# First stage in pieces and passes, reordered stage borders, a later spread of scales

## What was changed

At the start x comes in two halves of its columns and the first weight tile in two halves, in the order x left, tile left, tile right, x right. A tiny ScalarE copy behind the constants' arrival now precedes the first real one. The first quarter's high part is written by ScalarE and the second's by VectorE. `ffn0` runs its two first tiles by passes (`starting`), with the turns of quarters 2 and 3 between them, and the parameters come in two pieces (88 columns first). The memory rows' squares and turns move one step later.

At the borders quarters 0 and 1 are turned one unit earlier, VectorE writes the first low part ahead of the last addition, and the next stage begins with passes of high-part products, with the fourth quarter's turn between them (`opening`, `opening_by_feature`, `queries_decays`). For `ain` the second tile's split moves ahead of the low parts of quarters 2 and 3. In `in2` the spread of the scales stands between two later tiles, and the result banks of `bin` and `in2` move.

```diff
@@ -413,8 +414,12 @@
             for tb in range(TB):
-                sp.dma_start(X[:, tb, :], d["x"][tb * P:(tb + 1) * P, :]).then_inc(S["x_loaded"], 16)
-            for n in range(n_tiles):
+                sp.dma_start(X[:, tb, 0:512], d["x"][tb * P:(tb + 1) * P, 0:512]).then_inc(S["x_loaded"], 16)
+            sp.dma_start(RAW[:, 0, 0:TILE // 2], d["tiles"][0, :, 0:TILE // 2]).then_inc(S["w_first"], 16)
+            sp.dma_start(RAW[:, 0, TILE // 2:], d["tiles"][0, :, TILE // 2:]).then_inc(w_loaded[0], 16)
+            for tb in range(TB):
+                sp.dma_start(X[:, tb, 512:], d["x"][tb * P:(tb + 1) * P, 512:]).then_inc(S["x_right"], 16)
+            for n in range(1, n_tiles):
                 if n >= RING:
                 w = width(n)
@@ -507,10 +512,9 @@
-                for u in (0, 1):
-                    turned_hi(name, u)
-                for u in (2, 3):
-                    turned_hi(name, u)
+                if name != "ffn0":
+                    for u in range(4):
+                        turned_hi(name, u)
                 w_hi(n0 + 2)
                     first()
@@ -532,32 +536,50 @@
             act.dma_start(CON[:, 0:P], d["consts"][:, 0:P]).then_inc(S["con_loaded"], 16)
-            act.dma_start(PAR[:, :], d["params"]).then_inc(S["par_loaded"], 16)
-            w_hi(0)
+            act.dma_start(PAR[:, 0:GAINS], d["params"][:, 0:GAINS]).then_inc(S["par_loaded"], 16)
+            act.wait_ge(S["con_loaded"], 16)
+            nc.scalar.activation(TINY, con("ident", 0, 2), ACT.Copy)
+            act.wait_ge(S["par_loaded"], 16)
+            act.wait_ge(S["xt_ps"], 1)
+            for k in range(4):
+                last = nc.scalar.activation(XH[:, k, 0:P], bank(0)[:, k * P:(k + 1) * P], ACT.Copy, scale=gain("ffn0", k))
+            last.then_inc(S["hi_ready"], 2)
+            act.wait_ge(S["w_first"], 16)
+            nc.scalar.activation(WH[:, 0, 0:TILE // 2], RAW[:, 0, 0:TILE // 2], ACT.Copy).then_inc(S["w_first_hi"], 1)
+            act.wait_ge(w_loaded[0], 16)
+            nc.scalar.activation(WH[:, 0, TILE // 2:], RAW[:, 0, TILE // 2:], ACT.Copy).then_inc(S["w_hi"], 1)
+            turned_hi("ffn0", 2)
+            turned_hi("ffn0", 3)
             w_hi(1)
-            act.wait_ge(S["par_loaded"], 16)
             def x_squares():
+                act.dma_start(MEMT, d["mem"].rearrange("(b p) n -> p b n", p=P)).then_inc(S["mem_loaded"], 16)
                 act.dma_start(CON[:, P:], d["consts"][:, P:]).then_inc(S["con_loaded"], 16)
-                act.dma_start(MEMT, d["mem"].rearrange("(b p) n -> p b n", p=P)).then_inc(S["mem_loaded"], 16)
+                act.dma_start(PAR[:, GAINS:], d["params"][:, GAINS:]).then_inc(S["par_loaded"], 16)
                 act.wait_ge(S["x_loaded"], 32)
+                act.wait_ge(S["x_right"], 32)
                 squares(X, MSV)
                 deviation("ffn0")
-                act.wait_ge(S["mem_loaded"], 16)
-                squares(MEMT, MS1)
-                nc.scalar.activation(MS1, MS1, ACT.Sqrt, bias=EPS, scale=1.0 / D).then_inc(S["norm_sd"], 1)
+
+            def mem_squares(s):
+
+                if s == 1:
+                    act.wait_ge(S["mem_loaded"], 16)
+                    squares(MEMT, MS1)
+                    nc.scalar.activation(MS1, MS1, ACT.Sqrt, bias=EPS, scale=1.0 / D).then_inc(S["norm_sd"], 1)
-                if 2 <= s < 6:
-                    p = s - 2
+                if 3 <= s < 7:
+                    p = s - 3
                     act.wait_ge(S["memt_ps"], p + 1)
-            ffn(0, "ffn0", x_squares, mem_turned)
+            ffn(0, "ffn0", x_squares, mem_turned, mem_squares)
+            act.wait_ge(S["par_loaded"], 32)
             for u in range(4):
@@ -917,7 +939,7 @@
             act.wait_ge(S["tile_used"], n0 + 1)
-            nc.scalar.activation(QM[:, :, :], pairs(bank(5)), ACT.Copy).then_inc(S["qm_ready"], 1)
+            nc.scalar.activation(QM[:, :, :], PS[:, 5:7, 0:SEQ], ACT.Copy).then_inc(S["qm_ready"], 1)
             w_hi(n0 + 3)
             def nope_out(j):
@@ -1239,15 +1261,16 @@
-                for u in range(4):
+                for u in range(3):
                     add_ffn(prev, u)
                 turned_lo(name, 0)
+                add_ffn(prev, 3)
                 turned_lo(name, 1)
-                if name.startswith("ffn"):
+                if name.startswith("ffn") or name == "ain":
                     w_lo(tile0[name] + 1)
                 turned_lo(name, 3)
-                if not name.startswith("ffn"):
+                if name in ("bin", "in2"):
                     w_lo(tile0[name] + 1)
             def add_pairs(prev, u):
@@ -1261,37 +1284,44 @@
-                for u in range(4):
+                for u in range(3):
                     add_pairs(prev, u)
                 turned_lo(name, 0)
+                add_pairs(prev, 3)
                 turned_lo(name, 1)
-                if name.startswith("ffn"):
-                    w_lo(tile0[name] + 1)
+                w_lo(tile0[name] + 1)
                 turned_lo(name, 2)
                 turned_lo(name, 3)
-                if not name.startswith("ffn"):
-                    w_lo(tile0[name] + 1)
-            w_lo(0)
-            w_lo(1)
-            dve.wait_ge(S["par_loaded"], 16)
-
-            def mem_normed():
-                inverse("ffn0")
-                dve.wait_ge(S["norm_sd"], 2)
-                link(nc.vector.reciprocal(MS2, MS1))
-                for tb in range(TB):
-                    nc.vector.tensor_scalar(MEMT[:, tb, :], MEMT[:, tb, :], MS2[:, tb:tb + 1], None, ALU.mult).then_inc(S["memn_ready"], 1)
+            def mem_normed(s):
+                if s == 1:
+                    dve.wait_ge(S["norm_sd"], 2)
+                    link(nc.vector.reciprocal(MS2, MS1))
+                    for tb in range(TB):
+                        nc.vector.tensor_scalar(MEMT[:, tb, :], MEMT[:, tb, :], MS2[:, tb:tb + 1], None,
+                                                ALU.mult).then_inc(S["memn_ready"], 1)
             def ffn0_start():
-                for u in range(4):
-                    turned_lo("ffn0", u)
-
-            ffn(0, "ffn0", ffn0_start, mem_normed)
+
+                dve.wait_ge(S["par_loaded"], 16)
+                dve.wait_ge(S["xt_ps"], 2)
+                for k in range(4):
+                    last = nc.vector.tensor_scalar(XH[:, k, P:], bank(2)[:, k * P:(k + 1) * P], gain("ffn0", k), None, ALU.mult)
+                last.then_inc(S["x_first_hi"], 1)
+                dve.wait_ge(S["x_first_hi"], 1)
+                turned_lo("ffn0", 0)
+                turned_lo("ffn0", 1)
+                w_lo(0)
+                turned_lo("ffn0", 2)
+                turned_lo("ffn0", 3)
+                w_lo(1)
+
+            ffn(0, "ffn0", ffn0_start, lambda: inverse("ffn0"), mem_normed)
+            dve.wait_ge(S["par_loaded"], 32)
             after_ffn("ffn0", "ain")
             w_lo(n0 + 2)
@@ -1718,9 +1748,9 @@
-            def scaled_part(t, b, dst, sem):
+            def scaled_part(t, src, dst, sem):
                 dve.wait_ge(S["tile_used"], n0 + t + 1)
-                nc.vector.tensor_tensor(dst, pairs(bank(b)), over(RS[:, :], 2), ALU.mult).then_inc(sem, 1)
+                nc.vector.tensor_tensor(dst, src, over(RS[:, :], 2), ALU.mult).then_inc(sem, 1)
             order = {t: k for k, t in enumerate(taps)}
@@ -1769,8 +1799,8 @@
             link(nc.vector.tensor_tensor(RS2, RS[:, :], RS[:, :], ALU.mult))
-            scaled_part(0, 0, CA_, S["part_in"])
-            scaled_part(1, 1, CG_, S["part_in"])
+            scaled_part(0, PS[:, 6:8, SEQ:], CA_, S["part_in"])
+            scaled_part(1, pairs(bank(1)), CG_, S["part_in"])
             dve.wait_ge(S["mix_act"], 1)
             nc.vector.tensor_tensor(CC_[:, :, 30:30 + SEQ], CA_, CG_, ALU.mult).then_inc(S["conf_in"], 1)
@@ -1876,7 +1906,7 @@
                 if name == "ffn0":
-                    pe.wait_ge(S["x_loaded"], 32)
+                    pe.wait_ge(S["x_loaded" if half == 0 else "x_right"], 32)
                 else:
                 for k in range(4):
@@ -1917,6 +1947,28 @@
                 return last.then_inc(S["tile_used"], 1)
+
+            def opening_by_feature(name, n, outs):
+
+                v = 4 * version[name]
+                tile_ready(n)
+                for g in range(2):
+                    pe.wait_ge(S["hi_ready"], v + 2 * g + 2)
+                    for f in range(2):
+                        for part in (WH, WL):
+                            for k in range(4):
+                                at = (4 * g + k) * CW + f * P
+                                nc.tensor.matmul(outs[f], part[:, n % RING, at:at + P], XH[:, 4 * g + k, :],
+                                                 start=g == 0 and k == 0 and part is WH, stop=False, skip_group_check=True)
+                        if g == 0 and f == 0:
+                            turn(name, 3)
+                    pe.wait_ge(S["act_ready"], v + 2 * g + 2)
```

(136 more changed lines are left out.)

## The program it belongs to

```python
def rms_norm(x, g):
    xf = x.astype(jnp.float32)
    y = xf * lax.rsqrt(jnp.mean(xf * xf, axis=-1, keepdims=True) + EPS)
    return (y * g.astype(jnp.float32)).astype(x.dtype)

def swiglu(x, w_gu, w_down):
    gate, up = jnp.split(x @ w_gu, 2, axis=-1)
    return (jax.nn.silu(gate) * up) @ w_down

x = x + 0.5 * swiglu(rms_norm(x, ffn1_norm[l]), ffn1_w_gu[l], ffn1_w_down[l])
h = rms_norm(x, mix_norm[l]) @ a_w_in[i]          # ain; bin and in2 start in the same way
```

## Baseline

| | before |
|---|---|
| median of 3 runs | 1389.31 us (1388.78 to 1389.33) |
| profiled execution, its own time | 1389.41 us |
| its span | 1387.6 us |
| PE busy | 1339.8 us (97%) |
| DVE busy | 769.4 us (55%) |
| ACT busy | 695.6 us (50%) |
| chain that ended last | PE 91%, DVE 5%, ACT 2%, issue 1%, DMA 1% |

### Profiler output for the unedited kernel

One profiled execution on the slowest core, in us unless ns is written; L12 is line 12 of the kernel. 1 busy time (PEld: TensorE's weight loads), 2 busy tenths in 40 slices (PEclk: granted clock), 3 DMA queues, 4 the chain that ended last, 5 costly groups with the idle time before them and its releaser, 6 DMA issues.

```text
span 1387.6 us, 17374 instructions
## 1 busy us (share of the span) xinstructions
PE 1339.8 (97%) x7310; PEld 1122.1 (81%) x7310; DVE 769.4 (55%) x974; ACT 695.6 (50%) x938; POOL 5.1 (0%) x12
## 2 busy tenths in 40 slices
PE   6999999999979999999999999999999999999998
PEld 5888888889868888888787887788888897788887
DVE  4544447775446555464453456465444798655553
ACT  6444448763535444465443456364444667644442
POOL 0000000000000000000000000000000000000000
PEclk9999999999989999999999999999999999999999
DMA  7555545432117555545344532365555343455551
GB/s 279 203 182 183 189 145 185 149 122 93 62 37 282 196 194 182 184 177 185 124 179 152 192 128 94 122 228 182 184 190 195 133 148 122 155 198 192 181 183 61
DMA packets 34398, 228.10 MB, mean 164 GB/s; under 512 B 3664, under 2 KB 5968, under 8 KB 7824
## 3 DMA queue, kind: packets, MB, share of 16 engines
q1 hardware_dynamic: 32352, 218.30, 44.2%
q0 software_dynamic: 976, 6.03, 1.1%
q10 hardware_dynamic: 992, 2.66, 0.6%
HBM read 224.87 MB, written 2.10 MB: 164 GB/s over the span
## 4 chain that ended last, share of the span: by engine, by line
PE 91%; DVE 5%; ACT 2%; issue 1%; DMA 1%; SPq 0%; DVEq 0%; ACTq 0%
PE ps L1936 26%; PE ps L1938 25%; PE ps L1937 25%; PE ps L1873 7%; PE ps L1968 2%; PE ps L398 1%; PE ps L399 1%; PE ps L400 1%; DVE x_lo L1187 1%; DVE w_lo_part L1172 1%; DMA w_raw<-in_tiles 1%; ACT w_hi_part L450 1%; PE ps L1884 0%; PE ps L2093 0%; DVE arena L1383 0%
## 5 line engine op out<-in xcount | busy, mean ns | idle before, releaser
L1172 DVE TENSOR_TENSOR w_lo_part<-w_raw,w_hi_part 128x2048 fp32r<-128x2048 f32 (+1 forms) x208 | 472.3, 2272 | 403.1 <-ACT w_hi_part L450 402.9
L450 ACT ACTIVATE w_hi_part<-w_raw 128x2048 fp32r<-128x2048 f32 (+1 forms) x208 | 395.3, 1901 | 340.1 <-PE ps L1938 332.8
L1936 PE MATMUL ps<-w_hi_part,x_hi 128*128 128x512 f32 (+2 forms) x1152 | 452.1, 392 | 17.0 <-DVE x_lo L1187 9.2
L1938 PE MATMUL ps<-w_hi_part,x_lo 128*128 128x512 f32 (+2 forms) x1152 | 443.6, 385 | 0.0
L1937 PE MATMUL ps<-w_lo_part,x_hi 128*128 128x512 f32 (+2 forms) x1152 | 442.6, 384 | 0.0
L1936 PEld LDWEIGHTS ps<-w_hi_part,x_hi 128*128 128x128 f32 x1152 | 219.0, 190 | 59.2 <-issue 16.1
L1938 PEld LDWEIGHTS ps<-w_hi_part,x_lo 128*128 128x128 f32 x1152 | 218.4, 190 | 43.4
L1937 PEld LDWEIGHTS ps<-w_lo_part,x_hi 128*128 128x128 f32 x1152 | 219.1, 190 | 39.9
L1936 PE MATMUL ps<-w_hi_part,h_hi_part 128*128 128x512 f32 x456 | 182.1, 399 | 0.0
L1938 PE MATMUL ps<-w_hi_part,h_lo_part 128*128 128x512 f32 x456 | 178.1, 391 | 0.0
L1937 PE MATMUL ps<-w_lo_part,h_hi_part 128*128 128x512 f32 x456 | 177.5, 389 | 0.0
(11 more groups left out here) (359 smaller groups left out, 903.0 us busy)
## 6 DMA issues: line engine op xcount, KB each, us to landing
w_raw<-in_tiles SPq DMA_DIRECT2D x204, 1024.0 KB, 4.8
arena<-in_w_ukv POOLq DMA_DIRECT2D x1, 1536.0 KB, 11.1
arena<-in_w_dkv POOLq DMA_DIRECT2D x1, 1280.0 KB, 5.9
w_raw<-in_tiles SPq DMA_DIRECT2D x2, 536.0 KB, 3.8
x_res<-in_x SPq DMA_DIRECT2D x2, 512.0 KB, 4.8
arena<-in_mem ACTq DMA_DIRECT2D x1, 1024.0 KB, 10.2
bias_rows<-arena POOLq DMA_DIRECT2D x1, 1024.0 KB, 6.3
out_t<-t SPq DMA_DIRECT2D x4, 256.0 KB, 2.5
```

What stands on the lines that cost most here:

```text
L450: nc.scalar.activation(WH[:, n % RING, 0:w], RAW[:, n % RING, 0:w], ACT.Copy).then_inc(S["w_hi"], 1)
L1172: nc.vector.tensor_tensor(WL[:, n % RING, 0:w], RAW[:, n % RING, 0:w], WH[:, n % RING, 0:w], ALU.subtract).then_inc(S["w_split"], 1)
L1936: nc.tensor.matmul(o, a_hi, w_hi, start=start, stop=False, skip_group_check=True)
L1938: return nc.tensor.matmul(o, a_lo, w_hi, start=False, stop=stop, skip_group_check=True)
```

## Expected

The prediction took TensorE to bound nearly the whole span and summed its idle stretches: 6.8 (start) + 1.9 (feed-forward entries) + 3.5 (ain, bin, in2) = 12.2 us, so 1389.3 becomes 1377.1 us, range 1373.5 to 1382.0.

## On the chip

Run time went down by 1.1%.

| | before | after |
|---|---|---|
| median | 1389.32 us (4 runs, 1388.78 to 1389.37) | 1373.03 us (4 runs, 1371.77 to 1375.12) |
| ratio | | 0.9885, 95% interval 0.9868 to 0.9902 |
| profiled execution, its own time | 1389.41 us | 1375.12 us |
| its span | 1387.6 us | 1373.3 us |
| PE busy | 1339.8 us | 1337.3 us |

The kernel is 16.3 us faster by the medians and 14.3 us by the profiled spans. The four executions after the change lie in two groups: 1375.12 and 1374.27 us at a mean granted clock (the share of full speed that TensorE's clock was granted, over the span) of 0.991, and 1371.80 and 1371.77 us at 0.994. The profile is of the first group, and the profiled execution before was at 0.991 too.

The account below looks back on a forecast made before the run.

Parts of the forecast that it names:

- The start, forecast 6.8 us: Kernel start: first product near 9 us instead of 17.33, first tile's 24 products ending near 18 instead of 24.8; gain 6.8 us.
- The forecast's own terms: First tile: first product near 9 us, 24 products at 0.23, 2.2 us for slow pace, 1.8 us for transposes.
- The entries to the four feed-forwards, forecast 1.9 us: Four feed-forward stages following another stage: each one's 0.47 us wait is filled by high-part passes, 1.9 us together.
- ain, bin and in2, forecast 3.5 of 5.5 us: Entries to ain, bin and in2: waits of 5.5 us together, of which 3.5 were counted as gain.
- That part would come back as new waits: At ain, bin, in2: TensorE arrives some 2 us sooner, norm and later weight splits less than 1 us sooner.
- the half microsecond that was forecast: In in2: the later spread delays scaled parts ahead of a VectorE weight split, awaited half a microsecond, inside the 3.5.
- The strongest way to slower: VectorE's new order costs over 2 us at seven borders, start gains nothing: about 1393 us; chance of over 0.2% slower 0.02.

## Review

### Why the prediction was too high

The forecast was 1377.1 us, 12.2 below the kernel before, with 1373.5 as its lower bound. The measured median was 1373.03 us, a gain of 16.3. The direction and the mechanism held: TensorE's idle time at the start and at the borders was the price, and what was gained at the start was kept to the end (with the start alone changed the third weight tile began 8.0 us sooner, and the span was 9.8 us shorter). The main cause of the measured gain is that TensorE begins useful products sooner: 6.6 us at the start and 7.7 us at the borders and the end, 14.3 us in the profiled spans. Two steps of the forecast failed. Its sum sized the waits at the borders by the idle time that the timeline prints, which put the borders and the end 2.3 us too low (5.4 against 7.7). And it held the clock for the same in every execution. The remaining 2.0 us lie between the profiled spans and the medians: two of the four executions after the change ran in 1371.8 us at a mean granted clock of 0.994, two in 1374.3 and 1375.1 us at 0.991.

- **The start, forecast 6.8 us: right in size.** The first product was put near 9 us and stood at 9.34; the third tile began at 23.79 us where it began at 30.43, 6.64 us sooner. The forecast's own terms (9 us, 24 products at 0.23, 2.2 and 1.8 us) end at 18.5 us and not at 18, and the first tile of the kernel before ended at 25.0 and not at 24.8, so they give 6.5 us; the first tile ended at 18.35. With the pieces of the transfers kept and the passes taken out of the first stage, the third tile began at 25.34 us, so the pieces and the order of ScalarE and VectorE bring 5.09 us and the passes 1.55. That split is rough, as the third tile's start varied by 1.4 us over five traces with this start. The kernel without these passes was 1.9 us slower than the changed one at the same clock.
- **The entries to the four feed-forwards, forecast 1.9 us: mis-sized.** The sum took the idle time that the timeline prints before the first product, 0.47 us each. From start to start TensorE lost 0.75 us there: after twelve transposes at a pace of 0.11 us it should have gone on at 608.44 us and went on at 609.19. Of the 0.28 us between the two, 0.16 are the last transpose, which lasts 0.27 us at a pace of 0.11 and from whose modelled end the idle column counts, and 0.12 are small delays within the twelve. The lead grew by 0.73 to 0.77 us at each of the four, 3.0 us in all. The Trainium skill, "TensorE: Matmul & The Clock Gate", section "Step-by-step: what each phase is for", says that one matmul's drain is hidden only by the next one behind it; by that rule a wait costs the last matmul's drain on top of the idle time, and the traces agree, with 0.16 us.
- **ain, bin and in2, forecast 3.5 of 5.5 us: mis-sized in the same way.** They gave 0.28, 2.54 and 1.47 us, 4.3 together. From start to start bin's first wait alone had cost 2.10 us, where 1.82 was printed. That part would come back as new waits was right: ain had 0.50 us for a weight split and 1.18 us for ScalarE's evacuation of a group, which now ends after TensorE is there, and gave nearly everything back. in2 had 0.54 us for the weight split behind the spread, the half microsecond that was forecast. bin gave nothing back.
- **The end, not in the sum.** Turning one quarter sooner and the two before it one unit earlier also shortens the tail: 0.4 us.
- **The clock, not in the sum.** At 2.0 us it is nearly as large a miss as the borders. Nine executions of the changed kernel lay between 1371.6 and 1376.6 us, in step with their mean granted clock (0.994 to 0.989), with a median of 1374.28, which is above the forecast's lower bound. That the median of the first four fell below it is in part the chance of having two at 0.994 among them. At 0.991 the change is worth 14.9 us (medians of 1389.4 and 1374.5 us) and at 0.994 15.0 us (1386.7 and 1371.8 us), but at 0.989 only 12.3 us (1388.9 us, and one execution of 1376.6). One stretch at half clock on a busy TensorE costs 1.64 us: with only the start changed, the same work of the ain stage took 78.49 us without such a stretch and 80.13 us with it. That the quick executions lack such stretches was seen in no trace; the cause of their 2.7 us stays open.

The passes at the borders are what made the borders pay. With them taken out and the sooner turns and VectorE's order kept, the kernel was 4.1 to 4.5 us slower than the changed one at equal clock, and a border into a feed-forward gave 0.2 us in place of 0.75. The start alone took 1379.6 us and the borders alone 1383.9 us, 9.6 and 5.2 us below the kernel before. They add up to 14.8, between the 14.3 us of the spans and the 16.3 of the medians, but each was shifted by clock stretches: the start alone had one fewer in ain and a sooner rise of the clock at the start, the borders alone one more in bin. The strongest way to slower, waits of over 2 us at each border and a start that gains nothing, did not come: the largest new wait was 1.18 us.

### What to carry to other kernels

Where TensorE is the limit, size a wait by the distance between the starts of its neighbours less their pace, not by the idle time printed before it; the difference was 0.28 us at the first wait of each of seven borders. At a border, split the products into passes by operand and let the parts that are ready run first: the low parts' chain of additions and subtractions then lies under work instead of before it. Before a difference of 2 us in 1400 is explained, read the mean granted clock of every execution and compare executions of the same one, and where a trace exists, count its half-clock stretches, as the mean can mislead (below).

### What the runs showed of the hardware

The granted clock fell to half (1.2 of 2.4 GHz) for short stretches in the middle of the kernel. Before two of the five places of the kernel before (near 264 and 353 us) TensorE had shown no idle time for 10 us; before the other three (near 387, 871 and 888 us) it had been busy for 69%, 81% and 81% of some 10 us. The stretch near 264 us stood right behind 24 products of one column that took 2.73 us from 260.89 us on:

```profile
260.00:264.00 4.00, 4.00 (x33) 3.84 (x32) 1.79 (x5) 3.98 (x8) 0.00 (x0) 1.00 0.92 369
264.00:267.40 3.40, 3.40 (x19) 3.40 (x18) 3.36 (x9) 1.42 (x2) 0.00 (x0) 0.53 0.00 0
```

With only the start changed, the same 24 products ran 8 us sooner and the clock stayed at full speed behind them. So in these two traces the same instructions did and did not bring such a stretch, and when they ran is the difference that the record shows.

The slow part at the start differed from one execution to the next too: in five traces with the changed start the first product stood at 8.70 to 9.35 us, and by the pace the clock rose between some 12.5 and 15 us. The Trainium skill, "TensorE: Matmul & The Clock Gate", section "What's actually happening", says that the number of slow matmuls at the start of one and the same kernel varies from run to run; these five traces agree, with a third tile that began at 22.39 to 23.81 us.

The mean granted clock does not always count that slow start. In the kernel before the column prints full clock there, and with only the borders changed it prints half, at the same pace of 0.43 us a product:

```profile
17.33:21.70 4.37, 4.37 (x10) 3.44 (x11) 4.37 (x13) 4.37 (x8) 0.00 (x0) 1.00 0.97 355
```

```profile
17.00:22.70 5.70, 5.67 (x13) 4.46 (x14) 5.19 (x13) 5.68 (x9) 0.00 (x0) 0.50 0.97 345
```

So the second one's mean of 0.986 is low without being slower for it: its 1383.85 us are the time of two other executions of the same kernel at 0.990 (1383.97 and 1384.01 us).
